# A decoder block on eight cores: x1 turned one unit later, its squares summed in quarters

## The edit

x1's first block is turned after unit 14 of the output projection instead of after unit 13, and the others follow (after unit 15, and two behind it); the fourth block goes to bank 0 instead of bank 4. VectorE and ScalarE split one half per block of x1 instead of two, and the other four between the later steps of x1. The squares are no longer summed over all 16 feature slices by one reduction that is run twice; each quarter is reduced once by itself, copied beside itself, and TensorE adds the four by accumulated products behind the sixth half (before: one product behind the fourth) into bank 4 instead of bank 6. The second `up` product waits for the third block's square instead of for the root.

```diff
--- before.py
+++ after.py
@@ -69,7 +69,7 @@
 LEAD_GIVEN_UP = 3
 Y_RING = 3
 Y_BANK = (1, 3, 0)
-X1_BANK = (4, 5, 6, 4)
+X1_BANK = (4, 5, 6, 0)
 STEPS = 3 * NK
 CARRIED_RING = 3
 WEIGHS = PASSES * NK
@@ -386,7 +386,8 @@
         s_o1 = [sem("residual_low_rows"), sem("residual_high_rows")]
         s_x1 = sem("x1_transposed")
         s_x1g, s_x1h, s_x1l = sem("x1_times_g"), sem("x1_hi_made"), sem("x1_lo_made")
-        s_x1sq, s_x1sum, s_x1ss = sem("x1_squares"), sem("x1_squares_added"), sem("x1_sums_in_psum")
+        s_x1sq, s_x1part, s_x1sum = sem("x1_squares"), sem("x1_quarter_added"), sem("x1_quarter_doubled")
+        s_x1ss = sem("x1_sums_in_psum")
         s_mroot, s_mrstd = sem("mlp_root"), sem("mlp_rstd")
         s_upc, s_ht = sem("up_rows_copied"), sem("hidden_transposed")
         s_relu, s_rsq, s_hh, s_hid = sem("relu_made"), sem("relu_squared"), sem("hidden_hi"), sem("hidden_lo")
@@ -884,9 +885,11 @@
                     .then_inc(s_o1[1], 1)
                 if b >= 2:
                     x1_hi(b - 2)
-                split(2)
+                split(1)
             x1_hi(2)
+            split(2)
             x1_hi(3)
+            split(2)
 
             def copy_up(c):
                 act.wait_ge(*MULTIPLIED["up", 4 * c + 3, 1])
@@ -910,9 +913,9 @@
                 for h in range(8):
                     if (n > 0 or h >= 4) and not (n == LEAD_GIVEN_UP and h < 3) and done[0] < len(ORDER):
                         split(1)
-                    if n == 0 and h == 5:
+                    if n == 0 and h == 6:
                         act.wait_ge(s_x1ss, 1)
-                        nc.scalar.activation(mlp_root, bank[6][:, 0:1], ACT.Sqrt, bias=eps_c, scale=1.0 / D)\
+                        nc.scalar.activation(mlp_root, bank[X1_BANK[0]][:, 256:257], ACT.Sqrt, bias=eps_c, scale=1.0 / D)\
                             .then_inc(s_mroot, 1)
                     if h == 1 and turned is not None and turned < CHUNKS - 1:
                         relu_up(turned)
@@ -1211,19 +1214,38 @@
                 nc.vector.tensor_tensor(r, r, bank[b][0:NQ, :], ALU.add).then_inc(s_o1[0], 1)
                 if b >= 2:
                     x1_by_g(b - 2)
-                split(2)
+                split(1)
                 if b >= 2:
                     x1_lo(b - 2)
+
+            def x1_square_sums(b):
+
+                dve.wait_ge(s_x1sq, b + 1)
+                dve.wait_ge(s_x1l, b // 2 + 1)
+                squares = x1sq[:, 256 * b:256 * b + 256].rearrange("p (k q) -> p q k", q=NQ)
+                nc.vector.reduce_sum(x1g[:, P * b:P * b + NQ], squares, AX_X).then_inc(s_x1part, 1)
+
+            def x1_double_sums(b):
+
+                dve.wait_ge(s_x1part, b + 1)
+                nc.vector.tensor_scalar(x1g[:, P * b + NQ:P * b + P], x1g[:, P * b:P * b + NQ], 1.0, None, ALU.mult)\
+                    .then_inc(s_x1sum, 1)
+
             x1_by_g(2)
+            x1_square_sums(0)
+            x1_lo(2)
+            x1_double_sums(0)
+            split(1)
             x1_by_g(3)
-            x1_lo(2)
+            x1_square_sums(1)
             x1_lo(3)
-
-            dve.wait_ge(s_x1sq, 4)
-            dve.wait_ge(s_x1l, 4)
-            for i in range(2):
-                nc.vector.reduce_sum(x1g[:, NQ * i:NQ * i + NQ], x1sq.rearrange("p (k q) -> p q k", q=NQ), AX_X)\
-                    .then_inc(s_x1sum, 1)
+            x1_double_sums(1)
+            split(1)
+            x1_square_sums(2)
+            x1_square_sums(3)
+            x1_double_sums(2)
+            x1_double_sums(3)
+            split(2)
 
             def hidden_parts(c):
                 dve.wait_ge(s_rsq, c + 1)
@@ -1246,7 +1268,7 @@
                 for h in range(8):
                     if (n > 0 or h >= 4) and not (n == LEAD_GIVEN_UP and h < 3) and done[0] < len(ORDER):
                         split(1)
-                    if n == 0 and h == 6:
+                    if n == 0 and h == 7:
                         dve.wait_ge(s_mroot, 1)
                         nc.vector.reciprocal(mlp_rstd, mlp_root).then_inc(s_mrstd, 1)
                     if h == 2 and turned is not None and turned < CHUNKS - 1:
@@ -1562,9 +1584,6 @@
                 pe.wait_ge(s_o1[1], b + 1)
                 if b == 0:
                     own_rows_loaded(pe)
-                if b == 3:
-
-                    pe.wait_ge(s_x1sq, 1)
                 for k in range(4 * b, 4 * b + 4):
                     last = mm(bank[X1_BANK[b]][:, NQ * (k % 4):NQ * (k % 4) + NQ], x_dup[:, P * k:P * k + P],
                               halves[:, :], True)
@@ -1584,10 +1603,11 @@
                     turn_out(1)
                 if u == 4:
                     b_sums(1)
-                if u == NK - 3:
+                if u == NK - 2:
                     pe.wait_ge(s_broot, 2)
-                if u >= NK - 3:
-                    turn_x1(u - NK + 3)
+                if u >= NK - 2:
+                    turn_x1(u - NK + 2)
+            turn_x1(2)
             turn_x1(3)
 
             def up(c, h):
@@ -1596,7 +1616,7 @@
                 if h == 0 and c >= 2:
                     pe.wait_ge(s_upc, c - 1)
                 if h == 0 and c == 1:
-                    pe.wait_ge(s_mroot, 1)
+                    pe.wait_ge(s_x1sq, 3)
                 if c == 0:
                     pe.wait_ge(s_x1l, h // 2 + 1)
                 for i in range(2):
@@ -1634,9 +1654,11 @@
                 copied = MLP[n - 1][1] if n > 0 and MLP[n - 1][0] == "up" else None
                 for h in range(8):
                     up(c, h) if kind == "up" else down(c, h)
-                    if n == 0 and h == 3:
-                        pe.wait_ge(s_x1sum, 2)
-                        mm(bank[6][:, 0:2], x1g[:, 0:P], ones[:, 0:2], True).then_inc(s_x1ss, 1)
+                    if n == 0 and h == 5:
+                        for b in range(4):
+                            pe.wait_ge(s_x1sum, b + 1)
+                            last = mm(bank[X1_BANK[0]][:, 256:258], x1g[:, P * b:P * b + P], ones[:, 0:2], b == 0)
+                        last.then_inc(s_x1ss, 1)
                     if h == 4 and copied is not None:
                         turn_hidden(copied)
                     if n == len(MLP) - 1 and h in (3, 5):
```

## The computation

```python
x = x + mixed @ w_out[l]                       # x1
h = rmsnorm(x, g_mlp[l])                       # needs the mean of x1's squares for each token
x = x + jnp.square(jax.nn.relu(h @ w_mlp_in[l])) @ w_mlp_out[l]
return rmsnorm(x, g_final)
# 512 tokens, D_MODEL 2048, D_FF 8192, float32
```

## Where the time went without the edit

| | before |
|---|---|
| time, median of 3 runs | 731.9 us (729.99 to 732.87) |
| profiled execution, its time | 733.15 us |
| its span (slowest core; all cores) | 731.4 us (726.5 to 731.4) |
| TensorE matmul busy | 631.6 us (86%) |
| VectorE busy | 575.1 us (79%) |
| ScalarE busy | 513.1 us (70%) |
| DMA | 227.69 MB, mean 311 GB/s |
| chain that ended last | PE 39%, DMA 35%, DVE 20%, ACT 4% |

### Its profile

One profiled execution on the slowest core, in us unless ns is written; L12 is line 12 of the kernel. 1 busy time (PEld: TensorE's weight loads), 2 busy tenths in 40 slices (PEclk: granted clock), 3 DMA queues, 4 the chain that ended last, 5 costly groups with the idle time before them and its releaser, 6 DMA issues.

```text
span 731.4 us, 8989 instructions; the slowest of 8 cores (726.5 to 731.4 us)
## 1 busy us (share of the span) xinstructions
PE 631.6 (86%) x3300; PEld 490.1 (67%) x3300; DVE 575.1 (79%) x643; ACT 513.1 (70%) x671; POOL 4.9 (1%) x13
## 2 busy tenths in 40 slices
PE   4699999999999999898579999997778778787785
PEld 1588899999989989765468666664444445444442
DVE  3698844747568888899788999997777778777785
ACT  4588635646586877886578988977667666766774
POOL 0000010000000000000000000000000000000000
PEclk9999999999999999999788999999999999999999
DMA  8999999995995799999999999999999999999992
GB/s 256 340 329 338 328 266 323 332 334 187 296 328 176 270 306 344 339 322 340 319 293 329 337 340 339 330 325 339 340 339 336 334 342 341 336 333 337 335 319 55
DMA packets 33114, 227.69 MB, mean 311 GB/s; under 512 B 3776, under 2 KB 3904, under 8 KB 6256
## 3 DMA queue, kind: packets, MB, share of 16 engines
q1 hardware_dynamic: 32080, 225.10, 92.3%
q10 hardware_dynamic: 992, 2.03, 1.3%
HBM read 226.53 MB, written 0.58 MB: 311 GB/s over the span
## 4 chain that ended last, share of the span: by engine, by line
PE 39%; DMA 35%; DVE 20%; ACT 4%; issue 2%; SPq 0%; ACTq 0%; DVEq 0%
PE bank L1281 38%; DMA queries_and_late_slots<-w_down 10%; DVE w_parts_and_own L955 9%; DMA work<-w_down 9%; DVE x_parts L955 5%; DMA in_place_of_parts_or_own<-w_up 5%; DMA raw<-w_up 5%; DMA in_place_of_parts_or_own<-w_down 4%; DVE softplus_and_probs L955 2%; DMA raw<-wqb 2%; ACT w_parts_and_own L635 1%; DVE carried_ring L1145 1%; DVE work L1225 1%; PE bank L1389 0%; ACT x_parts L635 0%
## 5 line engine op out<-in xcount | busy, mean ns | idle before, releaser
L955 DVE TENSOR_TENSOR w_parts_and_own<-raw,w_parts_and_own 128x1024 fp32r<-128x1024 f32 x125 | 150.3, 1221 | 38.7 <-ACT w_parts_and_own L635 38.4
L635 ACT ACTIVATE w_parts_and_own<-raw 128x1024 fp32r<-128x1024 f32 x125 | 128.7, 1053 | 50.0 <-DMA raw<-w_up 17.9
L1281 PE MATMUL bank<-w_parts_and_own 128*128 128x512 f32 x452 | 131.4, 426 | 27.0 <-DVE w_parts_and_own L955 26.9
L1281 PEld LDWEIGHTS bank<-w_parts_and_own 128*128 128x128 f32 x452 | 82.1, 197 | 68.8 <-DVE w_parts_and_own L955 49.8
L955 DVE TENSOR_TENSOR x_parts<-raw,x_parts 128x1024 fp32r<-128x1024 f32 (+1 forms) x90 | 102.1, 1143 | 12.4 <-ACT x_parts L635 11.7
L1281 PE MATMUL bank<-w_parts_and_own,hidden 128*128 128x512 f32 x252 | 74.7, 427 | 25.2 <-DVE w_parts_and_own L955 20.7
L635 ACT ACTIVATE x_parts<-raw 128x1024 fp32r<-128x1024 f32 (+1 forms) x90 | 88.5, 990 | 7.3 <-DMA raw<-w_up 4.5
L955 DVE TENSOR_TENSOR w_parts_and_own<-work,w_parts_and_own 128x1024 fp32r<-128x1024 f32 x66 | 78.7, 1221 | 14.6 <-ACT w_parts_and_own L635 14.6
L1281 PE MATMUL bank<-carried_ring,x_parts 128*128 128x384 f32 (+4 forms) x480 | 80.4, 314 | 1.6 <-DVE carried_ring L960 1.5
L1281 PEld LDWEIGHTS bank<-w_parts_and_own,hidden 128*128 128x128 f32 x252 | 44.7, 194 | 52.5 <-DVE w_parts_and_own L955 40.7
L635 ACT ACTIVATE w_parts_and_own<-work 128x1024 fp32r<-128x1024 f32 x66 | 67.0, 1051 | 16.8 <-DMA work<-w_down 9.8
(11 more groups left out here) (192 smaller groups left out, 829.6 us busy)
## 6 DMA issues: line engine op xcount, KB each, us to landing
raw<-w_up SPq DMA_DIRECT2D x34, 1024.0 KB, 32.8
raw<-w_down SPq DMA_DIRECT2D x34, 1024.0 KB, 32.9
work<-w_up SPq DMA_DIRECT2D x17, 1024.0 KB, 22.4
work<-w_down SPq DMA_DIRECT2D x16, 1024.0 KB, 33.5
raw<-wqac SPq DMA_DIRECT2D x12, 1024.0 KB, 20.5
raw<-wk SPq DMA_DIRECT2D x10, 1024.0 KB, 19.4
raw<-wv SPq DMA_DIRECT2D x9, 1024.0 KB, 10.1
queries_and_late_slots<-w_up SPq DMA_DIRECT2D x9, 1024.0 KB, 16.3
```

Of the source, the lines that this page charges most:

```text
L635: nc.scalar.activation(hi if three_blocks(half) else parts[:, 0, :], src, ACT.Copy)\
L955: nc.vector.tensor_tensor(lo, split_cols(half, src), hi.bitcast(F32), ALU.subtract).then_inc(s_lo, 1)
L1281: return nc.tensor.matmul(o, a, b, start=start, stop=True, skip_group_check=True)
```

## Measured

The kernel needs nearly the same time, 0.29% less.

| | before | after |
|---|---|---|
| time, median of 22 runs each | 732.0 us | 730.7 us |
| ratio of undisturbed runs | | 0.9971 (95%: 0.9958 to 0.9984) |
| profiled execution, its time | 733.15 us | 731.57 us |
| its span, slowest core (all cores) | 731.4 us (726.5 to 731.4) | 729.7 us (721.9 to 729.7) |

Medians are over all runs, a few disturbed ones among them; the ratio leaves those out and is the result: 0.29% or 2.1 us faster (1.2 to 3.1), inside half a per cent. The forecast was 3.6 us.

What follows compares the result with a forecast made beforehand. The weight stream was taken to bound the kernel from the change to the end. Removing the dip gives 3.0 us, with part of the neighbouring loss 3.6: 731.9 - 3.6 = 728.3 us, range 725.3 to 731.7.

Steps and rivals of the forecast that it cites:

- The bound: From between output projection and MLP to the end, the weight stream binds; VectorE or TensorE savings count only through earlier-freed buffers.
- The dip in the stream: At 365 to 385 us the stream falls to 269 and 305 GB/s; an earlier refill should recover 3.0 us.
- the neighbouring stretches: Slices beside 365 to 385 us, down a few per cent, may hold 1 us more; part of it returns.
- How much earlier the refill comes: The split behind the two long reductions, put at 364.2 us, should come about 5 us earlier.
- The reductions: Before the late split, four quarters take 1.84 us for 3.68, with copies costing at most as much again: 0 to 1.8 saved.
- The waits: Before the long reductions VectorE idled 1.83 and 1.63 us for ScalarE; moved splits should fill 3.5 us of idle time.
- The gap between two issues: No buffer came free from 355.44 to 365.36 us; a 5 us earlier refill should halve this 9.9 us gap.
- Which part of the change does it: Of the late split's 5 us, 3.5 came from idle time, 0 to 1.8 from reductions, some from TensorE's waits.
- The way to slower: Splits 2 to 3 us later drain the DMA queue, single splits still wait for ScalarE: 736 us; slower had chance 0.08.

## Review

### Why the prediction was right in direction and too large

**The main cause of the gain.** VectorE reaches the split that frees the next two weight buffers sooner, so the weight stream, which bounds the kernel from there to the end, is refilled sooner. In the changed kernel that refill comes 2.8 us earlier (mean of eight cores; 1.3 us of it less work on VectorE, 1.5 less waiting) and the kernel takes 2.1 us less (1.2 to 3.1). What shows it: with the order of before and nothing changed but the two reductions cut from 3.68 to 1.14 us, the refill came 2.6 us earlier and the kernel took 2.3 us less; with 7.7 us of reductions whose result nobody reads put just ahead of that split, the refill came 4.8 us later than before and the kernel took 4.8 us more than before.

**The bound: the stream, not the busiest engine. Right.** The prediction held that a microsecond on VectorE or TensorE is worth only what it gives back to the stream. Against it spoke that VectorE is over 99% busy between 395 and 460 us and that nearly the whole chain of waits there is its own. The same 7.7 us of extra VectorE work, put at 425 us, left the stream at 344 GB/s and the time 1.2 us above the changed kernel (interval about 1.4 either way), while at 360 us it cost 6.9 us. In both places the extra work opened a gap of 9.9 us between two issues of transfers; the last unit issued ahead of it landed after 21.4 us at 425 us, and after 6.2 us at 360 us. From 540 to 700 us the stream moves 337 GB/s before and 339 after. The Trainium skill, "DMA: Bandwidth & Descriptors", section Specifications, gives about 358 GB/s as HBM's limit for one core; the trace stays some 5 to 6% under it.

**The dip in the stream: there, but less of it came back than forecast. This is the term that was too large.** The prediction took 3.0 us from 269 and 305 GB/s between 365 and 385 us, read on the slowest core of the profile, and added 0.6 us for the neighbouring stretches. That core had the deepest dip: 287 GB/s over the 20 us, where the mean of the eight cores was 304.5, which is (337 - 304.5)/337 x 20 = 1.9 us. After the change the mean is 329.9, so 0.4 us of it stay and 1.5 us come back there. The neighbours give 0.7: as a mean of the cores they went from 328 to 342 GB/s (345 to 355 us), from 334 to 330 (355 to 365) and from 329 to 344 (385 to 395). That makes 2.2 us beside the measured 2.1. The agreement is closer than the method: the changed kernel with 7.7 us more at 425 us does the same work up to there, and in its trace the cores moved 0.5 us' worth of bytes less between 345 and 395 us. That the mean over the cores is the right measure fits these numbers, but was not tested by itself.

**How much earlier the refill comes: forecast 5 us, measured 2.8 (3.2 on the slowest core of before).** The prediction put 3.5 us of this on VectorE's waits, to be filled by the splits that were moved, 0 to 1.8 on the reductions, and the rest on TensorE's waits. The reductions came out as forecast: VectorE was busy for 1.3 us less up to the refill, though the quarters, put at 0.46 us, take 0.60 to 0.62, with copies of 0.19. The waits were the miss: idle time fell by 1.5 us, not by 3.5. The largest waits were 1.84, 1.83 and 1.63 us before and are 1.83, 1.83 and 0.69 us after on its slowest core, because a single split still waits for ScalarE's half behind x1's own steps.

**The gap between two issues: forecast to be halved.** The long gap of 9.9 us shrank to 2.3, but one of 7.9 us arose ahead of it, as one split per block frees buffers more slowly. It meets a longer queue: the last unit issued ahead of it landed after 14.5 us, against 11.4 ahead of the old one (each on its slowest core).

**Which part of the change does it: left open by the prediction, which gave most to the new order (3.5 of 5 us).** With the new order and the old reductions the kernel gained 0.4 us (0.3 us slower to 1.0 faster), so nothing that can be measured; with the quarters in the old order it gained 1.5 us (0.8 to 2.1). The two together move the refill by more (2.8 us) than each alone added up (0.6 + 1.1). The surplus is waiting: VectorE idles for 5.8 us up to the refill before, for 5.4 with the new order alone, 5.9 with the quarters alone and 4.4 with both. The times are too coarse to show it.

**The way to slower: its first half came true, and the times show no cost.** The prediction let the splits ahead of the long wait, and with them their refills, come 1 to 3 us later and named as a risk that this drains the queue of transfers. The three refills there came 2.9, 4.7 and 4.2 us later than before. The queue did grow shorter: the last unit issued ahead of the late refill landed 7.1 us behind its issue, against 11.3 before (mean of eight cores). It did not run dry: the next refill followed 2.3 us later, and the DMA engines stayed at 0.95 to 1.00 between 355 and 365 us, where the mean stream is 330 GB/s, 334 before. Putting two splits per block back, which brings the last two of these refills back to their old place, gave 1.9 us against before, the same as the change within the intervals.

**Where luck comes in.** The range reached up to 731.7 us, 0.2 us under the time it started from, so that the measured 730.7 lies in it says little. Two terms, the waits and the dip, were each about twice too large; the direction does not hang on them, the size of 3.6 us does.

### What to carry to other kernels

When a stream of transfers sets the end, follow the issues of the transfers: find a gap between two of them that ends in a dip of the stream, and see which work stands ahead of the instruction that frees that buffer. A gap alone is no loss: compare it with the time from issue to landing, which tells how much is still queued (a gap of 9.9 us cost nothing that could be measured with 21.4 us queued, and 6.9 us of time with 6.2 queued). Shorten the work ahead of it first; here a reduction that was run twice was worth more than the order of the steps around it, and the order paid only once short steps were there to fill the waits. Look at the dip on all cores before sizing a gain; here the mean over the cores came nearer than the slowest one.

### What the runs showed of the hardware

- Two kinds of reductions on VectorE had different costs for each element. The sums over feature slices read elements 256 bytes apart: 1024 of them took about 1.88 us, 256 took 0.61, so 1.65 ns for each more. The filler, which reads each of 64 elements 56 times over, took 3.875 us for 3584, at most 1.08 ns each. The Trainium skill, "SBUF — State Buffer", section Specifications (TRN2), says that SBUF has lines of 16 bytes and that each step to another line costs extra; the two rates agree with that, though the distance itself was not varied.
- TensorE's granted clock does not explain the result. As a mean of the cores it was 0.80 between 335 and 345 us before and 1.00 after the change, and between 345 and 355 us 0.83 before and 0.68 after, there behind a wait of 3.0 us of TensorE for x1's fourth block. The new order with the old sums had the clock of the change (1.00, then 0.66) and gained 0.4 us; the old order with the sums cut short had the clock of before (0.79, then 0.84) and gained 2.3. With the 7.7 us at 425 us TensorE stood for 7.48 us and its clock in that stretch was 0.87, a mixture of its two levels (1.2 and 2.4 GHz), with the stream at 344 GB/s all the while.
